# Two halves instead of one block: the products that bring an expert's rows back to the tokens

### What does this kernel compute?

```python
def expert_block(args):
    xe, eid = args
    gu = xe @ w_gu[eid] + b_gu[eid]
    g, u = jnp.split(gu, 2, axis=-1)
    g = jnp.minimum(g, SWIGLU_LIMIT)
    u = jnp.clip(u, -SWIGLU_LIMIT, SWIGLU_LIMIT)
    act = (u + 1.0) * (g * jax.nn.sigmoid(SWIGLU_ALPHA * g))
    return act @ w_down[eid] + b_down[eid]

yb = lax.map(expert_block, (xb, blk_exp))
y = (yb.reshape(n_slots, d).astype(jnp.float32) * slot_w[:, None]).astype(t.dtype)
out = jax.ops.segment_sum(y, slot_tok, num_segments=n + 1)[:n]
```

### What does the change do?

`give` takes the token tiles to do. The first tile's two products stay behind gate/up row block 1; the second tile's two go behind row block 3. The waits stand ahead of the first half alone. The last call, after the loop, does both tiles at once as before.

```diff
-            def give(item):
-
-                pe.wait_ge(y_ready, item + 2)
-                pe.wait_ge(back_ready, item + 2)
-                for n in range(4):
+            def give(item, tiles=range(TT)):
+
+                if tiles[0] == 0:
+                    pe.wait_ge(y_ready, item + 2)
+                    pe.wait_ge(back_ready, item + 2)
+                for n in range(2 * tiles[0], 2 * tiles[-1] + 2):
                     tt, a = n // 2, n % 2
                     rows_ = slice(64 * a, 64 * a + 64)
                     M(bank[4 + n][:, :], back[rows_, tt * P:(tt + 1) * P], y_sb[rows_, :], start=True, stop=True
...
-                    if kt == 1:
-                        give(item - 1)
+                    if kt in (1, 3):
+                        give(item - 1, (kt // 2,))
```

### What did one profiled run look like?

One profiled execution on the slowest core, in us unless ns is written; L12 is line 12 of the kernel. 1 busy time (PEld: TensorE's weight loads), 2 busy tenths in 40 slices (PEclk: granted clock), 3 DMA queues, 4 the chain that ended last, 5 costly groups with the idle time before them and its releaser, 6 DMA issues.

```text
span 1303.0 us, 16754 instructions
## 1 busy us (share of the span) xinstructions
PE 1254.6 (96%) x5713; PEld 533.3 (41%) x5714; DVE 617.6 (47%) x1375; ACT 185.1 (14%) x390; POOL 14.1 (1%) x31
## 2 busy tenths in 40 slices
PE   6999999999999999999999999999999999899997
PEld 4876865454443333333333333333333333333332
DVE  2344698877354444344434433334443444334444
ACT  2101323341121100011000000111000111011002
POOL 0000000110000000000000000000000000000000
PEclk9999999999999999999999999999999999999999
DMA  9957675335889999999999999999999999999993
GB/s 353 337 206 288 228 248 194 129 130 197 357 320 425 428 428 429 429 429 428 428 428 429 429 428 429 429 428 428 429 429 428 430 428 429 379 432 427 428 430 157
DMA packets 59182, 477.52 MB, mean 366 GB/s; under 512 B 4991, under 2 KB 5076, under 8 KB 32532
## 3 DMA queue, kind: packets, MB, share of 16 engines
q1 hardware_dynamic: 58852, 476.11, 88.6%
q10 hardware_dynamic: 304, 1.06, 0.2%
HBM read 476.10 MB, written 1.05 MB: 366 GB/s over the span
## 4 chain that ended last, share of the span: by engine, by line
PE 73%; DMA 22%; DVE 2%; SPq 1%; issue 1%; ACT 0%; DVEq 0%; POOL 0%; ACTq 0%
PE bank L1933 23%; DMA down_ring<-in_w_down 21%; PE bank L1972 15%; PE bank L1766 7%; PE bank L1530 6%; PE bank L1565 4%; PE bank L1921 3%; PE bank L1891 3%; PE bank L1899 3%; PE bank L1822 2%; PE bank L1621 1%; DMA down_ring<-in_w_ada 1%; DVE scratch L852 1%; SPq L410 1%; PE bank L1910 1%
## 5 line engine op out<-in xcount | busy, mean ns | idle before, releaser
L1933 PE MATMUL bank<-gu_ring,scratch 128*64 128x512 f32 x2048 | 459.4, 595 | 0.4 <-DVE scratch L1270 0.4
L1933 PEld LDWEIGHTS bank<-gu_ring,scratch 128*64 128x64 f32 x2048 | 143.9, 137 | 282.9 <-issue 282.6
L1972 PE MATMUL bank<-down_ring,scratch 128*64 128x512 f32 x1024 | 235.5, 602 | 22.4 <-DMA down_ring<-in_w_down 21.4
L1972 PEld LDWEIGHTS bank<-down_ring,scratch 128*64 128x64 f32 x1024 | 70.6, 137 | 143.7 <-issue 129.5
L1333 DVE TENSOR_TENSOR scratch<-bank,bgu 128x512 f32<-128x512 f32 x32 | 22.1, 692 | 219.3 <-PE bank L1899 219.3
L748 ACT ACTIVATE scratch<-bank 128x512 f32<-128x512 f32 x32 | 19.1, 597 | 681.2 <-PE bank L1933 681.2
L1301 DVE TENSOR_TENSOR xres<-xres,bank 128x512 f32<-128x512 f32 x132 | 81.9, 682 | 58.0 <-PE bank L1921 58.0
L1530 PE MATMUL bank<-gu_ring 128*128 128x256 f32 x384 | 84.8, 380 | 0.0
L1530 PEld LDWEIGHTS bank<-gu_ring 128*128 128x128 f32 x384 | 72.4, 190 | 11.5 <-issue 1.3
L1899 PEld LDWEIGHTS bank<-ident,scratch 128*128 128x128 f32 x392 | 41.1, 141 | 80.2 <-issue 26.7
L1269 DVE TENSOR_TENSOR scratch<-bank,a 128x256 f32<-128x256 f32 x66 | 27.8, 421 | 96.1 <-PE bank L1899 96.1
(11 more groups left out here) (285 smaller groups left out, 971.2 us busy)
## 6 DMA issues: line engine op xcount, KB each, us to landing
gu_ring<-in_w_gu SPq DMA_DIRECT2D x128, 2048.0 KB, 25.5
down_ring<-in_w_down SPq DMA_DIRECT2D x64, 2048.0 KB, 18.8
gu_ring<-in_w_in SPq DMA_DIRECT2D x32, 1024.0 KB, 8.6
gu_ring<-in_w_ada SPq DMA_DIRECT2D x16, 1024.0 KB, 7.2
down_ring<-in_w_ada SPq DMA_DIRECT2D x8, 512.0 KB, 11.2
gu_ring<-in_w_ada SPq DMA_DIRECT2D x8, 512.0 KB, 11.5
gu_ring<-in_w_pa SPq DMA_DIRECT2D x4, 1024.0 KB, 8.5
gu_ring<-in_w_pb SPq DMA_DIRECT2D x4, 1024.0 KB, 8.5
```

The costliest lines, as they stand in the source:

```text
L1933: last = M(bank[f // 2][64 * a:64 * a + 64, :], xT[:, kt % 4, kt // 4, :], gu_ring[:, 8 * half + kt, f * 512:(f + 1) * 512], start=kt == 0 ...
L1972: last = M(bank[7][64 * a:64 * a + 64, :], act_sb[:, kt % 4, kt // 4, :], down_ring[:, kt // 2, (kt % 2) * D + a * 512:(kt % 2) * D + (a + ...
```

### How long did it take before?

| what | before |
|---|---|
| time, median of 3 runs (lowest to highest) | 1303.26 us (1301.99 to 1306.23) |
| time of the profiled execution | 1304.76 us |
| its span | 1303.0 us |
| PE busy | 1254.6 us (96%) |
| DMA, all queues | 366 GB/s over the span, 428 GB/s from 600 to 700 us |
| L1933, gate/up, busy (x instructions) | 459.4 us (x2048) |
| L1972, down, busy | 235.5 us (x1024) |
| L1921, give, busy | 65.6 us (x264, that is 33 times 8) |
| one give to the next in an undisturbed stretch (865.00 and 892.11 us) | 27.11 us |

### Did it help?

The edit hardly moved the run time (+0.30%).

| | before | after |
|---|---|---|
| time, median of 20 runs (lowest to highest) | 1303.65 us (1301.8 to 1306.26) | 1307.61 us (1304.66 to 1312.28) |
| time of the profiled execution | 1304.76 us | 1306.10 us |
| its span | 1303.0 us | 1304.3 us |

The ratio after to before is 1.0030, 95% interval 1.0023 to 1.0036: the change costs 3.0 to 4.7 us, most likely 4.0, which is 0.3% of the time. So the profiles are read for durations and waits here, and the size of the effect is taken from the medians.

The account below looks back on a forecast made before the run. The prediction took the weight stream to bound the expert loop up to about 856 us and PE alone from there to 1292 us. 15 gives times 0.36 us made 5.4 us, with 1308.5 us forecast, range 1304.8 to 1311.5.

Parts of the forecast that it names:

- sum of 5.4 us: Expert loop from 865 to 1268 us: 15 gives, each paying 0.36 us for its second break, 5.4 us in all.
- early breaks vanish in the weight waits: Experts before about 856 us lose the same per break, but their waits for down weights shrink by it (longest 2.2 us).
- a weight stream that sets the pace from the start: Expert loop up to about 856 us: weight stream sets the pace, PE waiting for down weights 20 times, 21.4 us in all.
- number 15, all behind the last weight wait: Gives from 865 to 1268 us, 27.11 us apart but for one further pass: 15, none with a later weight wait.
- The cost sits at the two switches, and a second break pays it again: Between gate/up and give on PE: going in and back costs 0.36 us, and a second break costs that again.
- The strongest way to the other side: Entry stall of 0.2 us belongs to the first give alone; a break costs 0.15 us or hides, about 1303 to 1305 us.

### Why was the prediction right, and where it was not?

**Direction and range.** 1308.5 us with 1304.8 to 1311.5 was forecast, slower with a chance of 0.70. Measured: 1307.61 us median against 1303.65, a ratio of 1.0030 (1.0023 to 1.0036). That the forecast lies within 0.9 us of the median is partly luck. Its sum of 5.4 us counts fifteen gives where only seven are paid for certain (2.5 us), and the measured 4.0 us are more than those 2.5 for reasons that it did not name.

**The main cause.** Each expert's gate/up is broken twice instead of once, and the second break costs PE 0.35 us: 0.20 going into four matmuls of the give (1.06 us for 0.86) and 0.15 coming back (3.58 us for 3.43 in sixteen gate/up matmuls). Give to give grew from 27.12 to 27.47 us. The prediction had sized this at 0.36 us. With all four products moved together behind row block 3, so that the place is the late one and the number of breaks the old one, the kernel took 1303.88 us against 1304.1 of the kernel before, and 27.12 us from give to give. The later place costs nothing; the break does.

The Trainium skill, page "TensorEngine Tiling (Array Packing)", section "Key Properties", says that changing the tiling mode, not just the tile, drains TensorE. The trace agrees: gate/up has its weights as 128 x 64 and the give as 64 x 128, and there is a loss at the change of shape in both directions (0.20 us in, 0.15 us back) and none between products of one shape (sixteen gate/up matmuls take 3.43 us, 0.214 each).

**That early breaks vanish in the weight waits.** This held. The waits for down weights shrank from 21.4 to 14.8 us. In kernels whose loop was cut in three, which alone cost 4.4 us, splitting only in experts 0 to 17 shortened the waits from 20.9 to 14.3 us and left the last 366.1 us of the span as long as without a split. Only the picture of a weight stream that sets the pace from the start was not exact: from 380 to 560 us neither trace has a weight wait. The seven gives from 381 to 544 us in the kernel before run on PE alone, and what their halves lose after the change is taken out of waits that come later. PE's waits from 600 to 640 us, before and after:

```profile
PE bank L1972 <- DMA down_ring<-in_w_down: 2.1, 2, 1.4
...
PE bank L1973 <- DMA down_ring<-in_w_down: 0.2, 1, 0.2
```

**The step that failed: "number 15, all behind the last weight wait".** The prediction took the weight wait that ended at 856 us for the last one, and 15 times 0.36 for the sum, 5.4 us. PE waits for weights once more at about 1075 us: 1.6 us in the profiled execution of before, 0.4 us after the change. The eight gives between the two places lose 2.8 us, and that wait hides as much of it as it is long. In the profiled execution of before a short fall of the granted clock at 856 us had already used up 1.7 us of it; in that of the kernel with the whole give moved, which had no such dip there, it was 2.9 us. From the landing at 856 us to the one at 1075 us the traces have 220.38 us before and 220.27 after, so the eight split gives were hidden whole in that execution of after. Only the seven gives behind it are paid for certain, 7 x 0.35 = 2.5 us. From the landing there to the end the traces have 226.55 us before and 228.94 after, 2.4 us more. The mechanism was right and the count was about twice too high, 15 for 7. The row with the waits' total and number doesn't say when they are; their places should have been read, not taken from one stretch of the chain.

**From 2.4 to 4.0 us.** The measured 4.0 us (3.0 to 4.7) is more than 2.5, and the rest stays open. One part that fits: with the wait at 1075 us used up, a clock dip between 856 and 1075 us is now paid, which before was hidden. A dip in the profiled execution of before cost 1.7 us there and was taken up whole. That it makes up the difference was argued, not shown, and the times give it no support. Executions of before from the later experiments, not timed beside those of after, have their mean granted clock on record: at a clock of 0.998 the mean time is 1302.8 us before (6 executions) and 1305.5 after (4), 2.7 us more, and at 0.995 it is 1306.0 (6) and 1308.1 (6), 2.1 us more; at 0.996 and 0.997 it is 3.2 and 3.3 us. If dips that before were hidden made the difference, it should grow towards the lower clock. What is shown is that the slack matters: in the kernels in three loops, in which that wait was gone, six splits between the two places cost 2.1 to 2.2 us, six times 0.35.

**"The cost sits at the two switches, and a second break pays it again".** Right for halves of two products, but no fixed price. With the give in four parts of one product each, a lone product took 1.05 us, as long as two of them, a break cost 0.77 us, an expert 29.86 us and the kernel 1366.64 us against 1304.1. Had the change split the give so, this reasoning would have given about 1320 us (15 times three breaks of 0.36 us).

**The strongest way to the other side**, that the short second part would not pay the entry cost, is ruled out: both halves take 1.06 us, and each is followed by gate/up matmuls that are 0.15 us late.

### What carries over to other kernels?

Work of another tile shape that is slipped between the products of a long accumulation should go in one block: each further block costs an entry and an exit, here 0.35 us for two products and 0.77 us for a single one. Before a cost per repetition is multiplied, list every wait on the path with its place and length. What lies ahead of a wait is free only up to that wait's length, and what lies behind the last one is paid in full. Such a wait also hides other disturbances, here a clock dip of 1.7 us, and one that is used up can't.

### What did the runs show of the hardware?

- A break for one product lasts as long as one for two: 1.05 and 1.06 us up to the next gate/up products, where 0.43 and 0.86 us are undisturbed. Four products in one block took 1.92 us for 1.72. So a block with weights of 64 x 128 between blocks of 128 x 64 did not get shorter than 1.05 us. What sets this was not tested.
- It is no floor for every change of shape. Two matmuls for transposes, with weights of 128 x 128, stand for 0.37 us between blocks of 128 x 64. Coming back to 128 x 64 costs 0.15 us there too: eight gate/up matmuls take 1.87 us behind four transposes, where 1.72 is undisturbed. Chain of before:

```profile
875.65 0.59 PE bank L1899 x4
876.23 1.87 PE bank L1933 x8
...
880.55 0.37 PE bank L1910 x2
```

- Behind a short idle of PE the granted clock was at half. In the profiled execution of before it was 0.66 in the mean from 855 to 860 us, behind a weight wait of 2.2 us (1.7 us lost). In the 4.2 us idle at the seam of the cut loops it fell to 0.50, and it stayed there until about 914 us, some 5 us into the products (2.7 us lost). It is no fixed answer: in the kernel with the whole give moved a wait of 2.2 us at the same place was followed by a granted clock of 1.00.
- Cutting PE's loop into three copies, with the same instructions in the same order, cost 4.4 us of 1303.7. PE stood idle for 4.2 us in the first expert of the second copy, with no wait to name; the third copy began without such a stall.
